# Quartered narrow products in a recurrent block, and a differential attention whose transposes and value products are set apart

## The chip, the core and the metric

The kernel runs on one core of one Trainium2 chip. The metric is the device time of the whole program in microseconds (us), as the median of several runs. TensorE (PE) multiplies, with weight loads (PEld) that overlap its products; VectorE (DVE), ScalarE (ACT) and GpSimd (POOL) do the elementwise work; SyncE (SP) issues nearly all DMA transfers. All data are float32.

## The reference

Two blocks in sequence over 256 tokens of 1024 features. The first has two layers of four attention branches, which the change doesn't touch. The second has two layers: differential attention and a mixture of experts; then a recurrent time mix (RWKV-7) and a mixture of experts. Its core, shortened:

```python
# differential attention: 8 heads, each with two softmax maps of 64 features
q, k, v = jnp.split(x @ w_qkv, 3, axis=-1)
s = einsum('bqhcd,bkhcd->bhcqk', q, k) * scale          # c = 0, 1
p = softmax(where(causal, s, -inf))
attn = p[:, :, 0] - lam_full * p[:, :, 1]
o = einsum('bhqk,bkhe->bqhe', attn, v)
o = o * rsqrt(mean(o * o) + eps) * subln_g * (1 - lambda_init)
out = o @ w_o

# recurrent time mix: 16 heads of 64; the parts that matter here
g = sigmoid(xg @ g1) @ g2                # g1: 1024 x 160, g2: 160 x 1024
y = wkv7_scan(r, decay, k, v, -kk, kk * a)
y = group_norm(y) * lnx_g + lnx_b
y = y + sum(r * k * r_k, -1, keepdims=True) * v          # "bon": one number per token and head
out = (y * g) @ w_o

# mixture of experts, after each: 32 experts, the best 2 of 8 in one group for each token
y = (silu(x @ w_gate[e]) * (x @ w_up[e])) @ w_down[e]
```

## The kernel before

The kernel has one hand-written program per engine: `tensor_program`, `vector_program`, `scalar_program`, `gpsimd_program`, `sync_program`. Each is a straight list of instructions in its own order. Engines wait for each other by name: the last instruction of a group counts a semaphore up and the name records the count (class `Done`); `wait_ge(*act("..."))` waits for it. Nothing reorders the lists, so an instruction that waits holds back all that is written behind it on that engine.

**PSUM.** Four tiles of 128 x 1024 serve as slots in rotation (class `Slots`, line 154). `take(name, *free)` gives the next slot that isn't held and returns the copies that must be done before it may be overwritten. A projection whose two parts are apart holds its slot in between.

**Weights.** Transfers of 2 MB go through four ring slots, and in expert stages through five more (four in the arena, one extra). SyncE issues them in order and waits, before each, for the product that frees its slot (`slot`, line 2816). The expert stage of one layer has 96 such transfers. Slots that the preceding stage uses are handed over as that stage ends: in attention when "da k1", "da v1", the value product and copies of unit (3,0), and "da out0" are done; in the recurrent block in the same manner.

**Differential attention** (`diff_attention`, line 775, and its counterparts in the vector and scalar programs). Queries, keys and values are projected in halves of 512 features: a half is 32 products of 128x256, or 16 of 128x512 for values. Attention goes over eight units (g, i): g is a pair of heads, i a tile of 128 queries, i = 1 (with 256 keys) before i = 0 (with 128). A unit passes through these steps: `score` on PE (4 products of 64 rows), score copy with mask and maximum on VectorE, four exponentials on ScalarE, normalisation and difference of the maps on VectorE, transposes on PE ("tr"), copy on ScalarE ("pt"), value product on PE ("pv"), copy on ScalarE ("o"). In `back(g, i)` transposes and value product stand one behind the other. After two pairs of heads the outputs are normed, transposed (`oT`) and multiplied by half of w_o (`out`, 16 products of 128x512 per token tile). `join` adds, norms, transposes and routes.

**Recurrent block** (`rwkv`, line 1145). In order on PE: k, the first low-rank products, r, "rw norm" (8 products with 32 columns each on four column groups), "rw g" (8 products of 128 columns and 8 of 32 columns, each with 256 elements), "rw kk0" and "rw kk2", "rw gt0" and "rw gt1" (for each token tile and half: a product over 128 rows and one over the remaining 32 rows, added in PSUM), "rw bon" (16 products of 128x128 weights with 2 elements, for the sums over each head), "rw v0", the pair products "N" and "D" (64x64 blocks), "rw v1", and the chunk algebra of 64x64 blocks ("sq", "ak", "inv", ...), of which some wait for masks on VectorE. "rw kk0" waits for VectorE's reciprocal ("rw ln"), "rw bon" for "rw rk". A float32 product shows as two records in the trace.

Of the kernel before, what the change touches and what calls it, by code (L numbers as in the profile page):

```python
# [153 lines left out]
class Slots:  # L154
# [6 lines left out]
    def restart(self):  # L161
        self.next, self.free, self.held = 0, [()] * len(self.tiles), set()
# [256 lines left out]
def tensor_program(t, m):  # L419
# [327 lines left out]
    def product(n, srcT, i, ks, *ready):  # L747

        name = f"{n} out{i}"
        if ks[0] == 0:  # L750
# [5 lines left out]
        for done in ready:  # L756
            t.wait_ge(*done)
        mm([(p[:, 512 * half:512 * half + 512], srcT[:, k, i * P:(i + 1) * P], wcols(m.w(f"{n} wo{half}"), KT, 512)[:, k, :],
             k == 0, k == KT - 1) for half in range(2) for k in ks], name if ks[-1] == KT - 1 else None)
# [15 lines left out]
    def diff_attention():  # L775
# [3 lines left out]
        def opened(n, part, *free):  # L779

            if part == 0:
                tile(n, *free)
                ps.held.add(ps.of[n])
                t.wait_ge(*m.w.landed(n))
            else:
                ps.held.discard(ps.of[n])
            return ps(n)

        def proj_qk(name, half, part):
            n = f"da {name}{half}"  # L790
            p = opened(n, part, (act, n))
            mm(proj_T(wcols(m.w(n), KT, 512), hT, KT, [(p[:, c * 256:(c + 1) * 256], slice(c * P, (c + 1) * P))
                                                       for c in (2 * part, 2 * part + 1)]), n if part else None)

        def proj_v(half, i):
            n = f"da v{half}"
            p = opened(n, i, (act, n))
# [3 lines left out]
                for k in range(KT)], n if i else None)  # L801
# [9 lines left out]
        def back(g, i):  # L811
# [22 lines left out]
        def out(i, half):  # L834
            product("da", d.oT, i, range(4 * half, 4 * half + 4), act(f"da oT{i}{half} out a"), dve(f"da oT{i}{half} out b"))
# [4 lines left out]
        for name in "qk":  # L840
            for part in range(2):
                proj_qk(name, 0, part)
# [302 lines left out]
    def rwkv():  # L1145
# [28 lines left out]
        lora2, g2a, g2b = c2[:, 0:1024], c2[:, 1024:2048], c2[0:32, 2048:3072]  # L1174
# [25 lines left out]
        lst += [(p[0:32, 256:512], lv[:, k, 256:288], r.xb[:, k, :], k == 0, k == 7) for k in range(KT)]  # L1200
# [65 lines left out]
        values(1)  # L1266
        for i in range(NT):
# [157 lines left out]
def vector_program(v, m):  # L1425
# [341 lines left out]
    def diff_attention():  # L1767
# [55 lines left out]
        squares(1, 0)  # L1823
        normed(1, 0)
        front(*units[4])
        squares(0, 0)
        back(*units[4])
        normed(0, 0)
        front(*units[5])
        oT_half(1, 0)  # L1830
        front(*units[6])
        back(*units[5])
        back(*units[6])
        front(*units[7])
        oT_half(0, 0)
        back(*units[7])
# [242 lines left out]
    def rwkv():  # L2079
# [59 lines left out]
        cp(r.bon, two(ps("rw bon"), 16), "rw bon")  # L2139
# [120 lines left out]
def scalar_program(s, m):  # L2260
# [201 lines left out]
    def diff_attention():  # L2462
# [26 lines left out]
        def back(g, i):  # L2489
            n = f"da{g}{i} "  # L2490
            s.wait_ge(*pe(n + "tr"))
            cp(d.PTb[i][:, 0:2 * P * (i + 1)], ps(n + "tr")[:, 0:2 * P * (i + 1)], n + "pt")
            s.wait_ge(*pe(n + "pv"))
# [20 lines left out]
        back(*units[0])  # L2514
        front(*units[2])
        back(*units[1])
        front(*units[3])
        qk_out("k", d.kT, 1)
        back(*units[2])
        rms(1, 0)  # L2520
        back(*units[3])
        front(*units[4])
        rms(0, 0)
        v_out(1)
        s.wait_ge(*dve("da sub"))
        oT_half(1, 0)
        back(*units[4])
        front(*units[5])
        front(*units[6])
        back(*units[5])  # L2530
        oT_half(0, 0)
        back(*units[6])
        front(*units[7])
        rms(1, 1)
        back(*units[7])
# [116 lines left out]
    def rwkv():  # L2652
# [35 lines left out]
        fn(sg[0:32, 1, :], p[0:32, 256:512], ACT.Sigmoid, "rw g out")  # L2688
# [81 lines left out]
def gpsimd_program(g, m):  # L2770
# [9 lines left out]
    for l in range(2):  # L2780
# [7 lines left out]
        if l == 0:  # L2788
# [7 lines left out]
            g.wait_ge(*dve("rw bon"))  # L2796
# [13 lines left out]
def sync_program(y, m):  # L2810
# [114 lines left out]
    for half in range(2):  # L2925
# [3 lines left out]
           (lambda s: s[0:32, 2048:3072], T["rw_g2_2"][0, 128:160]))  # L2929
# [159 lines left out]
```

## Time and profile before

| | us |
|---|---|
| median of 3 runs (2020.22 to 2021.73) | 2021.47 |
| the profiled execution | 2020.22 |
| its span | 2018.4 |
| PE busy | 1679.5 (83%) |
| PE weight loads busy | 1046.0 (52%) |
| DVE busy | 595.1 (29%) |
| ACT busy | 368.0 (18%) |
| POOL busy | 28.2 (1%) |
| DMA, mean | 266 GB/s, 536.64 MB |

Times below count from the span's start. The stages stand in this order: the first block to 637 us, differential attention to 791, experts to 1254, recurrent block to 1547, experts to the end. In a timeline row the columns are start, duration, engine, line, operation, written and read memory, tile shape (rows*columns of the array), operand shape and count; neighbouring instructions of one form are merged, and the bracket is idle time of the engine before them with what ended it. The program is the same in each run; a share of busy time says little where different stages have different limits.

### The profile page before, as it was taken

What the parts mean: (1) busy time and instruction counts of PE and PEld (TensorE: products, weight loads), DVE (VectorE), ACT (ScalarE), POOL (GpSimd) and SP (SyncE); (2) the same over time, 40 slices, a digit from 0 to 9 for tenths busy, and PEclk for the clock granted to TensorE, in tenths of its full rate; (3) what the DMA queues carried; (4) which work ended last, traced back from release to release, by engine and by line L of the source; (5) the groups of instructions that cost most, each with busy time, mean ns of one, the idle gap of its engine ahead of it and who ended that gap; (6) DMA issues with size and microseconds to landing.
All of it is one profiled execution on the core that took longest, in us unless ns stands there. A gap on an engine that the chain in (4) does not pass through costs nothing.

```text
span 2018.4 us, 28723 instructions
## 1 busy us (share of the span) xinstructions
PE 1679.5 (83%) x12454; PEld 1046.0 (52%) x12454; DVE 595.1 (29%) x1040; ACT 368.0 (18%) x727; POOL 28.2 (1%) x19
## 2 busy tenths in 40 slices
PE   9999999999999987856766797999887857765664
PEld 6888875888885844311222232767864322221211
DVE  1234221243221256211111123572365211201103
ACT  1343101343201241100000011231211100000001
POOL 0000000000000000000000000000300000000000
PEclk9999999999999997988787899989997999979977
DMA  8342344251454426999999997221244999999994
GB/s 372 105 157 79 151 174 167 83 158 64 158 202 182 167 84 267 428 426 427 427 427 427 426 418 335 105 84 55 77 197 187 428 427 425 427 427 426 428 427 204
DMA packets 48078, 536.64 MB, mean 266 GB/s; under 512 B 4484, under 2 KB 12932, under 8 KB 14888
## 3 DMA queue, kind: packets, MB, share of 16 engines
q1 hardware_dynamic: 46608, 527.88, 63.9%
q10 hardware_dynamic: 1304, 6.51, 0.8%
q8 instruction: 109, 1.79, 0.4%
q14 instruction: 57, 0.47, 0.1%
HBM read 533.32 MB, written 1.05 MB: 265 GB/s over the span
## 4 chain that ended last, share of the span: by engine, by line
PE 61%; DMA 32%; DVE 4%; ACT 2%; issue 1%; DVEq 0%; POOL 0%; ACTq 0%; POOLq 0%
PE ps L428 51%; DMA extra<-in_moe_w_gu 12%; DMA arena<-in_moe_w_gu 11%; PE ps L440 7%; DMA ring<-in_moe_w_gu 5%; DMA arena<-in_moe_w_down 4%; PE ps L446 3%; DVE x L1448 1%; ACT arena L2281 1%; DVE arena L1437 0%; DVE hb L1437 0%; DVE small L1471 0%; DVE arena L1452 0%; PE ps L435 0%; ACT arena L2277 0%
## 5 line engine op out<-in xcount | busy, mean ns | idle before, releaser
L428 PE MATMUL ps<-hT,ring 128*128 128x256 f32 (+1 forms) x1792 | 370.7, 368 | 0.0
L428 PEld LDWEIGHTS ps<-hT,ring 128*128 128x128 f32 (+1 forms) x1792 | 318.2, 186 | 44.7 <-issue 1.8
L440 PE MATMUL ps<-arena 128*32 128x512 f32 (+1 forms) x1348 | 203.3, 685 | 86.9 <-DMA arena<-in_moe_w_gu 67.1
L2281 ACT ACTIVATE arena<-ps 128x512 f32<-128x512 f32 (+4 forms) x146 | 93.8, 642 | 870.0 <-PE ps L440 501.6
L440 PE MATMUL ps<-ring,arena 128*32 128x512 f32 x1248 | 174.1, 688 | 93.0 <-DMA ring<-in_moe_w_gu 74.9
L1437 DVE TENSOR_TENSOR arena<-arena,ps 128x256 f32<-128x256 f32 (+2 forms) x78 | 41.1, 527 | 526.8 <-ACT arena L2277 442.2
L428 PE MATMUL ps<-arena 64*64 64x64 f32 (+8 forms) x2080 | 159.3, 293 | 36.1 <-ACT arena L2559 22.3
L440 PEld LDWEIGHTS ps<-arena 128*32 128x32 f32 (+1 forms) x1348 | 48.9, 125 | 224.7 <-DMA arena<-in_moe_w_gu 99.3
L428 PEld LDWEIGHTS ps<-arena 64*64 64x64 f32 (+3 forms) x2080 | 108.1, 154 | 86.0 <-ACT arena L2559 49.4
L440 PEld LDWEIGHTS ps<-ring,arena 128*32 128x32 f32 x1248 | 37.8, 118 | 204.9 <-DMA ring<-in_moe_w_gu 104.7
L428 PE MATMUL ps<-ring,hT 128*128 128x256 f32 (+3 forms) x512 | 140.1, 432 | 0.9 <-DVE hT L1460 0.9
L428 PE MATMUL ps<-arena,ring 128*128 128x256 f32 (+2 forms) x928 | 130.3, 315 | 5.2 <-DVE arena L1448 2.8
L428 PEld LDWEIGHTS ps<-arena,ring 128*128 128x128 f32 (+2 forms) x928 | 113.7, 169 | 20.1 <-DVE arena L1448 4.6
L428 PEld LDWEIGHTS ps<-ring,hT 128*128 128x128 f32 x512 | 92.0, 190 | 43.3 <-issue 28.7
L428 PE MATMUL ps<-ring,arena 64*64 64x64 f32 (+4 forms) x688 | 88.3, 347 | 7.2 <-ACT arena L2281 2.9
L2052 DVE TENSOR_TENSOR mT<-mT,ps 128x1024 f32<-128x1024 f32 x29 | 35.4, 1222 | 163.7 <-PE ps L428 163.7
L446 PEld LDWEIGHTS ps<-tcom,arena 128*128 128x128 f32 (+1 forms) x368 | 41.9, 143 | 64.0 <-issue 59.9
L446 PE MATMUL ps<-tcom,arena 128*128 128x128 f32 (+1 forms) x368 | 53.1, 281 | 24.6 <-ACT arena L2281 24.6
L428 PE MATMUL ps<-arena,x 128*128 128x128 f32 x512 | 70.5, 297 | 1.6 <-DVE arena L1437 1.6
L2277 ACT ACT_TABLE_LOAD x49 | 62.9, 1283 | 38.0 <-DVE arena L1460 21.5
L428 PEld LDWEIGHTS ps<-arena,x 128*128 128x128 f32 x512 | 67.8, 214 | 3.5 <-DVE arena L1437 1.8
L428 PEld LDWEIGHTS ps<-ring,arena 64*64 64x64 f32 (+3 forms) x688 | 41.1, 140 | 49.0 <-issue 40.2
(188 smaller groups left out, 1305.7 us busy)
## 6 DMA issues: line engine op xcount, KB each, us to landing
arena<-in_moe_w_gu SPq DMA_DIRECT2D x57, 2048.0 KB, 41.4
ring<-in_moe_w_gu SPq DMA_DIRECT2D x49, 2048.0 KB, 41.4
ring<-in_moe_w_down SPq DMA_DIRECT2D x35, 2048.0 KB, 41.4
arena<-in_moe_w_down SPq DMA_DIRECT2D x29, 2048.0 KB, 41.2
extra<-in_moe_w_gu SPq DMA_DIRECT2D x22, 2048.0 KB, 41.3
ring<-in_w_merge SPq DMA_DIRECT2D x16, 2048.0 KB, 8.4
ring<-in_w_in SPq DMA_DIRECT2D x9, 2048.0 KB, 7.2
ring<-in_attn_w_qkv SPq DMA_DIRECT2D x6, 2048.0 KB, 7.2
```

What stands on the lines that cost most here:

```text
L428: i = t.matmul(o, l, r, start=first, stop=last, skip_group_check=True)
L440: i = t.matmul(o, l, r, start=first, stop=last, skip_group_check=True)
L446: i = t.transpose(o, a, e)
L1437: v.tensor_tensor(o, a, b, op).then_inc(*dve.one(name))
L1448: v.scalar_tensor_tensor(out=o, in0=a, scalar=s, in1=b, op0=op0, op1=op1).then_inc(*dve.one(name))
L2052: v.tensor_tensor(acc[:, 0, :], acc[:, 0, :], psum[1], ADD).then_inc(*added(0, before, pr))
L2277: s.activation(o, a, f, **k).then_inc(*act.one(name))
L2281: s.activation(o, a, ACT.Copy).then_inc(*act.one(name))
```

## The change

1. *Slots.* A slot can be marked `late`: the next tile that would take it takes the following one, once.
2. *Differential attention.* `back` is split on PE and ACT into `turned` (transposes, copy) and `values` (value product, copy). Projections can be issued by quarters (q, k) or by parts of the sum (v), and output products by halves of the columns. The order is rewritten so that such a piece stands between the transposes and the value product of a unit. VectorE's and ScalarE's orders follow.
3. *"rw g".* The 8 products into 32 columns become 32 products of 64 elements: token quarter j goes to column group j. The sigmoid is taken of [128, 64] instead of [32, 256].
4. *"rw gt".* The rows 128 to 159 of g2 are loaded four times, to each 32-row group. Both tiles are taken first; four full products, then eight of 32 rows into 64 columns.
5. *"rw bon".* 8 products with the table "hnd32" as weights (32 columns, four column groups), 256 elements each. The sums arrive transposed, are copied by VectorE, transposed on PE by four transposes after "rw v1" (a new tile "rw bonT") and copied to `r.bon` by VectorE. GpSimd waits for "rw bonT".

```diff
-        while self.next % n in self.held:
+        while self.next % n in self.held | self.late:
+            if self.next % n not in self.held:
+                self.late.discard(self.next % n)
             self.next += 1
...
-        def back(g, i):
+        def turned(g, i):
             n = f"da{g}{i} "
             a = (d.Sb, d.S2)[g % 2][i][:, 0:2 * P * (i + 1)]
             p = tile(n + "tr", (act, n + "pt"))
             t.wait_ge(*dve(n + "a"))
             tr([(p[:, c * P:(c + 1) * P], a[:, c * P:(c + 1) * P], idn) for c in range(2 * (i + 1))], n + "tr")
+
+        def values(g, i):
+            n = f"da{g}{i} "
             p = tile(n + "pv", (act, n + "o"))
             t.wait_ge(*act(n + "pt"))
+            t.wait_ge(*act(f"da v{g // 2}"))
...
         score(*units[0])
-        proj_qk("q", 1, 0)
+        proj_qk("q", 1, 0, 1)
         score(*units[1])
-        proj_qk("q", 1, 1)
+        proj_qk("q", 1, 2, 3)
+        turned(*units[0])
         score(*units[2])
-        back(*units[0])
         proj_qk("k", 1, 0)
-        back(*units[1])
+        values(*units[0])
+        turned(*units[1])
+        proj_qk("k", 1, 1)
+        values(*units[1])
         score(*units[3])
-        proj_qk("k", 1, 1)
-        back(*units[2])
-        proj_v(1, 0)
+        proj_qk("k", 1, 2)
+        turned(*units[2])
+        proj_qk("k", 1, 3)
+        ps.late.add(ps.of["da k1"])
+        values(*units[2])
+        turned(*units[3])
         score(*units[4])
-        back(*units[3])
-        proj_v(1, 1)
+        proj_v(1, 0, range(4))
+        values(*units[3])
         score(*units[5])
+        proj_v(1, 0, range(4, KT))
+        proj_v(1, 1, range(4))
+        turned(*units[4])
+        score(*units[6])
+        proj_v(1, 1, range(4, KT))
         oT(1, 0)
-        back(*units[4])
-        score(*units[6])
-        out(1, 0)
-        back(*units[5])
         score(*units[7])
         oT(0, 0)
-        back(*units[6])
-        out(0, 0)
-        back(*units[7])
-        for i in (1, 0):
-            oT(i, 1)
-            out(i, 1)
+        turned(*units[5])
+        out(1, 0, (0,))
+        values(*units[4])
+        values(*units[5])
+        turned(*units[6])
+        out(1, 0, (1,))
+        values(*units[6])
+        turned(*units[7])
+        out(0, 0, (0,))
+        values(*units[7])
+        oT(1, 1)
+        out(0, 0, (1,))
+        oT(0, 1)
+        out(1, 1)
+        out(0, 1)
...
-        lst += [(p[0:32, 256:512], lv[:, k, 256:288], r.xb[:, k, :], k == 0, k == 7) for k in range(KT)]
+        lst += [(p[32 * j:32 * j + 32, 256:320], lv[:, k, 256:288], r.xb[:, k, 64 * j:64 * j + 64], k == 0, k == 7)
+                for k in range(KT) for j in range(4)]
...
-        for i in range(NT):
-            p = tile(f"rw gt{i}", (act, f"rw gt{i}"))
-            t.wait_ge(*act("rw g out"))
-            mm([(p[:, n * 512:(n + 1) * 512], a[:, i * P:(i + 1) * P], b[:, n * 512:(n + 1) * 512], first, not first)
-                for n in range(2) for a, b, first in ((sg[:, 0, :], g2a, True), (sg[0:32, 1, :], g2b, False))], f"rw gt{i}")
+        gts = [tile(f"rw gt{i}", (act, f"rw gt{i}")) for i in range(NT)]
+        t.wait_ge(*act("rw g out"))
+        mm([(gts[i][:, n * 512:(n + 1) * 512], sg[:, 0, i * P:(i + 1) * P], g2a[:, n * 512:(n + 1) * 512], True, False)
+            for i in range(NT) for n in range(2)])
+        mm([(gts[j // 2][64 * (j % 2):64 * (j % 2) + 64, n * 512:(n + 1) * 512], sg[32 * j:32 * j + 32, 1, 0:64],
+             g2b[32 * j:32 * j + 32, n * 512:(n + 1) * 512], False, True) for n in range(2) for j in range(4)], "rw gt0")
+        pe.name("rw gt1")
...
-        mm([(p[:, i * 512 + 2 * k:i * 512 + 2 * k + 2], r.xa[:, k, i * P:(i + 1) * P], tab["hnd"], True, True)
-            for i in range(NT) for k in range(KT)], "rw bon")
+        mm([(p[32 * (k % 4):32 * (k % 4) + 32, 512 * (k // 4):512 * (k // 4) + 256], tab["hnd32"], r.xa[:, k, :], True, True)
+            for k in range(KT)], "rw bon")
...
         values(1)
+        p = tile("rw bonT", (dve, "rw bonT"))
+        t.wait_ge(*dve("rw bon"))
+        tr([(p[:, (2 * i + f) * P:(2 * i + f + 1) * P], r.xx[:, 4 + f, i * P:(i + 1) * P], idn) for i in range(NT) for f in range(2)], "rw bonT")
...
# VectorE, behind "rw kk out" and behind the masks of N and D
-        cp(r.bon, two(ps("rw bon"), 16), "rw bon")
+        cp(xx[:, 4:6, :], two(ps("rw bon"), 256), "rw bon")
...
+        v.wait_ge(*pe("rw bonT"))
+        cp(r.bon.rearrange("p t (f q c) -> p (t f) q c", f=2, q=4),
+           ps("rw bonT")[:, 0:512].rearrange("p (g q n) -> p g q n", g=4, q=4)[:, :, :, 0:2], "rw bonT")
...
# ScalarE's new order in attention, from unit 0
+        turned(0); front(2); values(0); turned(1); values(1); front(3); turned(2); qk_out("k", d.kT, 1)
+        values(2); turned(3); rms(1, 0); values(3); front(4); rms(0, 0); front(5); turned(4); v_out(1)
+        oT_half(1, 0); front(6); turned(5); oT_half(0, 0); front(7); values(4); values(5); turned(6)
+        values(6); turned(7); rms(1, 1); values(7)
...
# SyncE, the last part of "rw lora2"
-           (lambda s: s[0:32, 2048:3072], T["rw_g2_2"][0, 128:160]))
+           *[((lambda j: lambda s: s[32 * j:32 * j + 32, 2048:3072])(j), T["rw_g2_2"][0, 128:160]) for j in range(4)])
```

(The block for ScalarE's order is shortened: numbers stand for `*units[n]`, and its lines are joined.)

## Rows read from the trace of the kernel before

**Rows 1.** The page, the chain that ended last by engine.
```profile
PE 61%; DMA 32%; DVE 4%; ACT 2%; issue 1%; DVEq 0%; POOL 0%; ACTq 0%; POOLq 0%
```

**Rows 2.** Busy time by stretches of 10 us: engines, clock, DMA share, GB/s.
```profile
790.00:800.00 10.00, 8.00 (x40) 7.87 (x41) 6.98 (x34) 1.01 (x3) 0.00 (x0) 0.54 0.00 0
...
1550.00:1560.00 10.00, 8.30 (x60) 6.54 (x64) 7.34 (x31) 1.20 (x2) 0.00 (x0) 0.82 0.00 1
```

**Rows 3.** SP's timeline (start, duration of issue); the page's DMA issues (median to landing).
```profile
803.96 0.33 SPq L2833 DMA_DIRECT2D extra<-in_moe_w_gu  x1
...
1559.69 0.33 SPq L2833 DMA_DIRECT2D extra<-in_moe_w_gu  x1
...
ring<-in_rw_w_rkv SPq DMA_DIRECT2D x6, 2048.0 KB, 7.9
```

**Rows 4.** PE's timeline in differential attention.
```profile
690.80 0.66 PE L446 MATMUL ps<-tcom,arena 128*128 128x128 f32 x4
692.23 1.13 PE L428 MATMUL ps<-arena 128*128 128x128 f32 x8 [0.78 <-ACT arena L2281]
...
765.47 7.10 PE L428 MATMUL ps<-ring,arena 128*128 128x512 f32 x16 [0.67 <-DVE arena L1442]
772.41 1.04 PE L446 MATMUL ps<-tcom,x 128*128 128x128 f32 x8
```

**Rows 5.** Timelines of ACT and DVE: v's copy, unit (3,1)'s first exponential, its difference.
```profile
729.62 1.02 ACT L2281 ACTIVATE arena<-ps 128x1024 f32<-128x1024 f32 x1 [0.30 <-PE ps L428]
...
738.52 0.51 ACT L2277 ACTIVATE arena<-arena,small 128x256 f32<-128x256 f32 x1
...
742.79 0.69 DVE L1437 TENSOR_TENSOR arena<-arena 128x512 f32<-128x512 f32 x1
```

**Rows 6.** PE's timeline in the recurrent block: norm, g, kk, gt, bon, v0, pairs, v1, sq.
```profile
1332.94 1.07 PE L428 MATMUL ps<-arena,tcom 128*32 128x256 f32 x16
...
1337.59 3.16 PEld L428 LDWEIGHTS ps<-mT,ring 128*32 128x32 f32 x16 [0.33 <-issue]
1341.16 1.16 PE L428 MATMUL ps<-arena,tcom 32*128 32x256 f32 x16
1342.25 8.50 PE L428 MATMUL ps<-ring,arena 128*128 128x512 f32 x16
...
1350.68 5.67 PE L428 MATMUL ps<-tcom,arena 128*128 128x2 f32 x32
...
1356.20 17.05 PE L428 MATMUL ps<-ring,hb 128*128 128x512 f32 x32
...
1373.18 3.96 PE L428 MATMUL ps<-arena 64*64 64x64 f32 x256
...
1377.08 14.00 PE L428 MATMUL ps<-ring,hb 128*128 128x512 f32 x32
...
1391.01 2.08 PE L428 MATMUL ps<-ring,arena 64*64 64x64 f32 x64
...
1400.86 0.14 PEld L428 LDWEIGHTS ps<-ring,arena 64*64 64x64 f32 x1
1400.91 0.22 PE L428 MATMUL ps<-ring,arena 64*64 64x64 f32 x1
```

**Rows 7.** DVE and SP beside it: reciprocal, "rw rk", "rw kk out", issue of v's weights.
```profile
1336.10 3.35 DVE L1456 RECIPROCAL arena<-arena 128x512 f32<-128x512 f32 x1 [1.33 <-ACT arena L2277]
...
1341.26 9.84 SPq L2833 DMA_DIRECT2D ring<-in_rw_w_rkv  x2
...
1345.02 4.13 DVE L1448 SCALAR_TENSOR_TENSOR arena<-arena,vec 128x256 f32<-128x256 f32 x8
...
1358.93 2.29 DVE L1448 SCALAR_TENSOR_TENSOR arena<-arena 128x2048 f32<-128x2048 f32 x1
```

**Rows 8.** Stretches of 1 us; the number before the last two is the granted clock.
```profile
1352.00:1353.00 1.00, 1.00 (x7) 1.00 (x7) 1.00 (x1) 0.00 (x0) 0.00 (x0) 0.58 0.49 131
...
1362.00:1363.00 1.00, 1.00 (x3) 0.42 (x2) 0.00 (x0) 0.00 (x0) 0.00 (x0) 0.80 0.00 0
```

More of the change, by code:

```diff
@@ L745, in final_norm, with product @@
         tr([(p[:, k * P:(k + 1) * P], x[:, i, k * P:(k + 1) * P], idn) for k in range(KT)], f"fn{i}")
-    def product(n, srcT, i, ks, *ready):
+    def product(n, srcT, i, ks, *ready, halves=range(2)):
         name = f"{n} out{i}"
-        if ks[0] == 0:
+        if ks[0] == 0 and halves[0] == 0:
             tile(name, (dve, f"{n} ln{i}"))
@@ L758, in product @@
         mm([(p[:, 512 * half:512 * half + 512], srcT[:, k, i * P:(i + 1) * P], wcols(m.w(f"{n} wo{half}"), KT, 512)[:, k, :],
-             k == 0, k == KT - 1) for half in range(2) for k in ks], name if ks[-1] == KT - 1 else None)
+             k == 0, k == KT - 1) for half in halves for k in ks], name if ks[-1] == KT - 1 and halves[-1] == 1 else None)
     def join(n, l, tiles):
@@ L777, in diff_attention, with opened @@
         units = [(g, i) for g in range(4) for i in (1, 0)]
-        def opened(n, part, *free):
-            if part == 0:
+        def opened(n, first, last, *free):
+            if first:
                 tile(n, *free)
@@ L784, in opened, with proj_qk, proj_v @@
                 t.wait_ge(*m.w.landed(n))
-            else:
+            if last:
                 ps.held.discard(ps.of[n])
             return ps(n)
-        def proj_qk(name, half, part):
+        def proj_qk(name, half, *cs):
             n = f"da {name}{half}"
[L791 to L795, printed above, removed]
+            p = opened(n, cs[0] == 0, cs[-1] == 3, (act, n))
+            mm(proj_T(wcols(m.w(n), KT, 512), hT, KT, [(p[:, c * 256:(c + 1) * 256], slice(c * P, (c + 1) * P)) for c in cs]),
+               n if cs[-1] == 3 else None)
+        def proj_v(half, i, ks=range(KT)):
             n = f"da v{half}"
-            p = opened(n, i, (act, n))
+            done = i == 1 and ks[-1] == KT - 1
+            p = opened(n, i == 0 and ks[0] == 0, done, (act, n))
             t.wait_ge(*act(f"fn{i} out a"))
@@ L800, in proj_v @@
             mm([(p[:, i * 512:(i + 1) * 512], hT[:, k, i * P:(i + 1) * P], wcols(m.w(n), KT, 512)[:, k, :], k == 0, k == KT - 1)
-                for k in range(KT)], n if i else None)
+                for k in ks], n if done else None)
         def score(g, i):
@@ L832, in oT, with out @@
                 for k in range(4)], name)
-        def out(i, half):
-            product("da", d.oT, i, range(4 * half, 4 * half + 4), act(f"da oT{i}{half} out a"), dve(f"da oT{i}{half} out b"))
+        def out(i, half, halves=range(2)):
+            product("da", d.oT, i, range(4 * half, 4 * half + 4), act(f"da oT{i}{half} out a"), dve(f"da oT{i}{half} out b"), halves=halves)
         proj_v(0, 0)
@@ L1823, in diff_attention @@
         squares(1, 0)
+        front(*units[4])
         normed(1, 0)
-        front(*units[4])
         squares(0, 0)
+        front(*units[5])
         back(*units[4])
         normed(0, 0)
-        front(*units[5])
+        back(*units[5])
+        front(*units[6])
         oT_half(1, 0)
-        front(*units[6])
-        back(*units[5])
-        back(*units[6])
         front(*units[7])
         oT_half(0, 0)
+        back(*units[6])
         back(*units[7])
@@ L2513, in diff_attention @@
         qk_out("q", d.qT, 1)
-        back(*units[0])
+        turned(*units[0])
         front(*units[2])
-        back(*units[1])
+        values(*units[0])
+        turned(*units[1])
+        values(*units[1])
         front(*units[3])
+        turned(*units[2])
         qk_out("k", d.kT, 1)
-        back(*units[2])
+        values(*units[2])
+        turned(*units[3])
         rms(1, 0)
-        back(*units[3])
+        values(*units[3])
         front(*units[4])
         rms(0, 0)
+        front(*units[5])
+        turned(*units[4])
         v_out(1)
@@ L2526, in diff_attention @@
         oT_half(1, 0)
-        back(*units[4])
-        front(*units[5])
         front(*units[6])
-        back(*units[5])
+        turned(*units[5])
         oT_half(0, 0)
-        back(*units[6])
         front(*units[7])
+        values(*units[4])
+        values(*units[5])
+        turned(*units[6])
+        values(*units[6])
+        turned(*units[7])
         rms(1, 1)
-        back(*units[7])
+        values(*units[7])
         oT_half(1, 1)
@@ L2795, in gpsimd_program @@
             r = m.rw
[L2796 removed]
+            g.wait_ge(*dve("rw bonT"))
             g.wait_ge(*act("rw v1"))
```

13 lines of the change are left out of this document (7 added, 6 removed).

## The prediction

> **What bounds the kernel now.** I read the chain that ended last first: TensorE (PE) holds 61% of it and DMA 32% [rows 1]. So no single resource bounds the kernel, and each changed stage has to be asked what it hands on. Next, the busy time by stretches of time: DMA is empty just before each expert stage (790 to 800 us and 1550 to 1560 us) [rows 2]. The issue queue says why: every buffer is already filled, and the next transfer leaves at 803.96 and 1559.69, when the first expert products release one [rows 3]. The expert stream is therefore anchored to PE's arrival, not to an earlier transfer. Time saved on PE in front of either expert stage moves everything behind it by the same amount. That is the first step of the forecast: savings count once each, at full size.
>
> **Differential attention (690 to 772 us).** In PE's timeline the column in brackets is idle time. The transposes of a block start at 690.80 and its value product at 692.23, after ScalarE's copy: 0.78 idle. The four transposes themselves last 4 x 0.11, from eight in 1.04 less a pipeline end (the row of 772.41) [rows 4], so 1.43 - 0.44 = 0.99 us pass with nothing issued, 0.2 more than the bracket, which counts a modelled pipeline end as busy. Such brackets stand 12 times from 692.23 to 765.47 (0.78, 0.56, 1.11, 0.78, 0.57, 1.11, 0.96, 0.56, 0.91, 0.57, 0.67, 0.67): 9.25 us, plus 12 x 0.2 = 11.6 us (first and last of them) [rows 4]. Three kinds: transposes to value product; a full slot of PSUM waiting for a projection's copy (two of 1.11); transposed outputs to the last products (two of 0.67). The change removes no instruction here: it puts a quarter projection, half a value projection or half an output product between each producer and its consumer. The shortest such piece is 3.4 us, against a copy of 0.4 to 1.0 us, so all of the first kind is covered; "late" makes the next tile skip the slot whose copy has just begun, which covers the second; both oT's now precede two products of 7 us, which covers the third.
>
> What is late next: the chain through the other engines for unit (3,1). Behind the last value projection ScalarE queues its copy (1.02), the scaled copy of oT (0.5, an estimate: half as much data), then the exponentials; from the first of those to the end of VectorE's difference are 743.48 - 738.52 = 4.96 us [rows 5]. With releases that is 6.8 us. PE has in that time two oT's (0.9), a score (0.6), two transposes (0.2), half an output product (3.4) and two value products (1.5) = 6.6. So there 0.2 us stay, some 0.3 each at two oT places, and more boundaries between pieces: some 14, of which I put 0.05 each. Kept: 11.6 - 0.8 - 0.7 = **10.1 us**. Bounds: 11.6 (nothing stays) and 5 (at half the places a new wait of the old size stands instead). The join behind it (second output tile, norm, routing) has the same order and length.
>
> **Recurrent block (1333 to 1391 us).** Step by step:
> - g's narrow product: 8 products into 32 columns take 3.16 us of weight loads in sequence (the row of 1337.59) [rows 6]. They become 32 products of 64 elements over four column groups. Nearest rows: 256 records (two make a product) of 64x64 in 3.96 us, 15.5 ns each [rows 6], so 64 records take 1.0 us; one at a time at the full rate they take 3.5, as before (rival 4 goes beyond). I take 1.2. PE would be ready at 1338.8, but the next product waits for VectorE's reciprocal, which ends at 1336.10 + 3.35 = 1339.45 [rows 7]. It starts at 1339.6 instead of 1341.16: 1.55 us gained; the rest of the 2.2 is lost to this wait.
> - gt: eight full and eight 32-row products alternate, 1342.25 to 1350.68, 8.43 us [rows 6]. After: 8 records of 512 elements in full height at 0.44 each (14.00 / 32, v1's row), 3.5 us; then eight 32x64 products on four row groups, four at a time, 2 x 0.87 = 1.7; two changes of tile shape, an estimate of 0.2 each from 8.43 - 16 x 0.44 over eight changes: 5.6 us. The bound on the far side is eight in sequence, 7.0 instead of 1.7. Start 1340.8, end 1346.4.
> - bon waits for VectorE: its eight operations of 4.13 us in all (1345.02 to 1349.15) follow the kk products, so they end 1.5 earlier, at 1347.65 [rows 7]. So PE idles 1.3 us; this, not PE, is last now.
> - bon: 32 products of 2 columns are weight loads alone, 5.67 us [rows 6]. After, 8 products in the very form of "rw norm": 16 records in 1.07 us. The first v product starts at 1348.8 instead of 1356.20: **7.4 us**.
> - [...] If the clock stays, **3.05 us** more. I take that: the narrow stretch shrinks from 18 to 10 us and its emptiest part is gone. Bounds 0 and 3.05.
> - Added: four transposes after v1, 4 x 0.11 = **-0.45**; their copy (some 0.2 on VectorE) stands before masks that wait for PE anyway; the copy of bon, 512 instead of 32 columns (an estimate of 0.7, the VectorE row of that width in [rows 5]) ends near 1359.6, before v0 ends at 1362.7; three more small transfers of lora2, issued at 1241 and needed at 1301. The extra tile moves each PSUM slot by one; the tile four back has been copied by then in each case, as each product takes 1 to 2 us and each copy 1.
> - v0's weights are issued when g releases the slot (1341.26 [rows 7], then 1338.9); such a transfer takes 7.9 us [rows 3], so 1346.8, 2.0 us before the need.
> - "kk out" ends at 1358.93 + 2.29 = 1361.2, then 1.5 earlier, 1359.7; the first pair product needs it at 1362.7. Hidden by 3 us.
> Sum: 7.4 + 3.05 - 0.45 = **10.0 us**, bounds 4 and 11.
>
> [...] Pairs of the gt products sit in different row groups and write one PSUM bank. The trace has that case: the products at 1391.01 go diagonally, both halves into one bank, 64 records in 2.08 us, 33 ns each, where one at a time would need 55 (an eighth of v1's 0.44) [rows 6]. [...]
>
> **The sum.** The profiled execution took 2020.22 us (span 2018.4 and 1.8 around it), 1.25 under the median of 2021.47. 2020.2 - 10.1 - 10.0 = 2000.1; against the median 2001.3. Forecast 2001 us.
>
> **Rivals.**
> 1. *The clock falls all the same* (PE still idles 1.3 us between half-filled products). For it: it fell there before. Against: bon now fills all four column groups. Then v0 keeps its 3.05, and bon lengthens by 1: 2005 us.
> 2. *A new wait takes the old one's place in attention.* Unit (3,1)'s chain has no slack, and each microsecond that ScalarE's order adds there or at the second oT goes straight to PE. At the bound of 5 us: 2006 us. Against it: every other consumer has 3.4 us of cover.
> 3. *The stream of experts does not move*: its time is set by transfers issued before. Then 2021, no change. Against it: the empty DMA in rows 2.
> 4. *Slower: weight loads of g's quarters do not overlap.* If a load into one column group waits until the product in flight on the same 128 rows is out, each of 64 records costs its whole latency, 0.22 for a 64-element product and 0.14 for its load [rows 6], 0.36 us: 23.0 instead of 1.2. The first 0.8 us of that hide behind the reciprocal: 2001 + 21 = 2022 us; over 0.33 us a record the whole change is lost. Against it: "rw norm" has 16 records of 0.22 us each (256 elements, half of v1's) done in 1.07 us on four column groups, which is possible only if loads pass under products [rows 6]. The 64-element form itself isn't shown. [...]
>
> **Numbers.** Forecast as worked out 0.68 (1997 to 2003.5), clock 0.12, new waits 0.12, stream fixed 0.04, slower 0.04. The range 1997 to 2008 leaves out the last two and little more. Within 0.2% (4 us, about what a measurement of this kernel tells from nothing) 0.04; slower 0.04; faster 0.92.
>
> **What would show it.** In attention: brackets of PE between 690 and 762 that sum to under 2 us; out0's end near 762. In the recurrent block: g's 64 narrow records in 1 to 1.7 us; gt in 5.6; bon starting right behind VectorE's last multiplication; clock 1.00 throughout and both v products at 13.9 us; pair products 10.5 us nearer to the block's start. Both expert stages as long as before, within 1 us, with DMA still empty before them. Wrong if the second bracket sum stays above 5 us, if a record of g's quarters takes over 50 ns, or if the expert stages lengthen.

## The result, and the profile after

| | before | after |
|---|---|---|
| median of 3 runs, us | 2021.47 | 2007.26 (2005.98 to 2010.28) |
| ratio | | 0.9934, 95% interval 0.9912 to 0.9957 |
| the profiled execution, its span | 2020.22, 2018.4 | 2007.26, 2005.5 |

The change is faster by 0.66%. It gave 13.0 us between the two profiled executions where the sum had 20.1. The chain by engine is divided as before, PE 61% and DMA 32% [rows 1].

Both changed stages did nearly what the sum said. Differential attention, PE's timeline of the changed kernel (start, duration, engine, line, operation, memory, tile, operands, count, idle before it):
```profile
747.48 13.90 PE L430 MATMUL ps<-ring,arena 128*128 128x512 f32 x32
761.21 1.04 PE L448 MATMUL ps<-tcom,x 128*128 128x128 f32 x8
763.13 1.95 PE L430 MATMUL ps<-rw,hT 128*128 128x36 f32 x16 [0.88 <-DVE hT L1488]
```
Against [rows 4]: not one of the twelve brackets is left between 687 and 761 us, and the transposes behind the last output product start at 761.21 instead of 772.41. The last bracket is in the join. SP's timeline shows that the expert stream moved with it, in both expert stages:
```profile
792.80 0.33 SPq L2875 DMA_DIRECT2D extra<-in_moe_w_gu  x1
...
1546.29 0.33 SPq L2875 DMA_DIRECT2D extra<-in_moe_w_gu  x1
```
The first transfer that a released buffer lets go leaves 11.2 us earlier in the first expert stage and 13.4 in the second [rows 3]. DMA is still empty before both, 0.00 and 0.06 busy against [rows 2] (stretches of 10 us; behind the engines stand the granted clock, the share of DMA and GB/s):
```profile
780.00:790.00 10.00, 8.97 (x46) 8.60 (x46) 6.51 (x30) 1.20 (x4) 0.00 (x0) 0.59 0.00 0
...
1530.00:1540.00 10.00, 5.79 (x26) 5.69 (x27) 6.89 (x36) 0.41 (x2) 0.00 (x0) 0.50 0.06 26
```
The recurrent block, PE's and PEld's timelines: norm, g's narrow weight loads, kk, gt, bon, v0, pairs, v1, the bonus's transposes, sq.
```profile
1327.99 1.07 PE L430 MATMUL ps<-arena,tcom 128*32 128x256 f32 x16
...
1334.65 1.27 PE L430 MATMUL ps<-arena,tcom 32*128 32x256 f32 x16 [0.91 <-DVE arena L1484]
1335.85 5.58 PE L430 MATMUL ps<-ring,arena 128*128 128x512 f32 x24
1342.78 1.07 PE L430 MATMUL ps<-arena,tcom 128*32 128x256 f32 x16 [1.35 <-DVE arena L1476]
1343.78 14.00 PE L430 MATMUL ps<-ring,hb 128*128 128x512 f32 x32
1357.71 3.60 PE L430 MATMUL ps<-arena 64*64 64x64 f32 x228
1362.21 0.68 PE L430 MATMUL ps<-arena 64*64 64x64 f32 x28 [0.91 <-issue]
1362.83 14.00 PE L430 MATMUL ps<-ring,hb 128*128 128x512 f32 x32
1376.66 0.60 PE L448 MATMUL ps<-tcom,arena 128*128 128x128 f32 x4
1377.19 2.08 PE L430 MATMUL ps<-ring,arena 64*64 64x64 f32 x64
...
1332.64 0.94 PEld L430 LDWEIGHTS ps<-mT,ring 128*32 128x32 f32 x64 [0.33 <-issue]
```
Counted from "rw norm" (1332.94 before [rows 6], 1327.99 now), v0 starts 7.5 us earlier and both v products take 14.00 us. What is new is the idle inside the pairs. It ends in "issue": nothing that the profile shows was missing.

So 11.2 us arrive in the first expert stage, but "rw norm" stands only 4.95 us earlier. Between them 6.2 us were lost. Most of it is in one place, the chain of waits of the changed kernel (start, duration, what), then of the kernel before:
```profile
1189.30 1.13 PE ps L430 x4
...
1191.29 0.11 issue
1191.40 2.77 PE ps L437 x20
1194.17 2.34 issue
1196.51 4.89 PE ps L437 x26
...
1207.93 7.00 PE ps L442 x64
```
```profile
1200.12 1.13 PE ps L428 x4
...
1202.11 0.42 issue
1202.53 5.36 PE ps L435 x48
...
1213.99 7.00 PE ps L440 x64
```
10.8 us ahead at the first line, 6.1 at the last. The 48 records (24 products; the expectations below call each record a product) are the first of the "rare" case of expert pair 14, to whose code PE jumps: it lies at the program's end and is the same in both kernels. In the changed one PE stands still after 20 of them, with no data and no buffer missing, and the clock falls behind that idle:
```profile
1194.00:1196.00 2.00, 0.17 (x2) 1.00 1.04 434
...
1198.00:1200.00 2.00, 2.00 (x16) 0.50 0.98 418
```
(PE busy, granted clock, DMA share, GB/s.) The page's row for the queue that feeds instructions suggested what it waits for:
```profile
q8 instruction: 108, 1.77, 0.4%
```
108 transfers of 16 KB each. How many instructions that is can be estimated from the trace of the kernel before: to 637 us it has 6404 records of PE and PEld (3202 each) and 25 of these transfers, 256 records to one, and from 1303 to 1547 us 7775 records and 30 transfers, 259 to one. So 16 KB are some 256 instructions. In the changed kernel the queue has none between 1189 and 1194 and one between 1194 and 1196, in the idle. The change adds 3 instructions to PE's program ahead of the first expert stage and 91 ahead of the code to which it jumps.

### The profile page after: what moved, and what is told of

Same layout as the page of the kernel before. It is cut to its first block, busy times and chain, and to the rows that moved or that the text cites. A ratio compares the mean times of both kernels' runs of the same rounds, so it can differ in the third digit from the quotient of the medians.

```text
span 2005.5 us, 28819 instructions
## 1 busy us (share of the span) xinstructions
PE 1673.0 (83%) x12498; PEld 1039.1 (52%) x12498; DVE 595.8 (30%) x1041; ACT 367.9 (18%) x727; POOL 28.2 (1%) x19
## 3 DMA queue, kind: packets, MB, share of 16 engines
q8 instruction: 108, 1.77, 0.4%
## 4 chain that ended last, share of the span: by engine, by line
PE 61%; DMA 32%; DVE 4%; ACT 1%; issue 1%; DVEq 0%; POOL 0%; ACTq 0%; POOLq 0%
PE ps L430 51%; DMA arena<-in_moe_w_gu 27%; PE ps L442 7%; DMA ring<-in_moe_w_gu 5%; PE ps L448 3%; DVE x L1476 1%; DVE arena L1465 1%; ACT arena L2312 0%; DVE arena L1476 0%; PE ps L437 0%; DVE small L1499 0%; ACT arena L2308 0%; DVE hT L1488 0%; DVE hb L1465 0%; DVE arena L1480 0%
```

## Experiments

Every experiment ran beside the kernel before; ratios are to it. Where a kernel has waits that are long satisfied as filling, two of them make one instruction of the program: by the pages, 330 waits add 165 instructions in experiment 1 (28984 for 28819) and 182 add 91 in 2 (28814 for 28723). Nothing of the computation is left out in any.

**1 and 2. The place of the code, at the program's end.** Ahead of `rare0()`:
```
+    for _ in range(330):           # in 2, on the kernel before: 182
+        t.wait_ge(*pool("zeros"))
     rare0()
     rare1()
```
The expectations below count in blocks of 256 instructions and 16 KB: the size is that of the queue's rows above, the number is the estimate behind them. Where such a block begins no trace shows; the places named in them are my reckoning, and so is what the jump fetches.

> The changed kernel with 330 waits that are satisfied long before (165 instructions of the compiled program, no work) put ahead of the code of TensorE's rarely taken expert blocks, at the end of its program, so that these blocks lie at the same place within a block of 256 instructions (16 KB, the size of one transfer of the instruction queue) as they do in the kernel before. Theory, instruction fetch: the changed kernel gave back 4.8 us in the first expert stage because at the jump into pair 14's rare block only some 40 instructions were left in the 16 KB that the jump fetched (some 135 in the kernel before); with the old alignment the 2.34 us idle ahead of the products at L437 falls to about 0.4 us, TensorE's clock doesn't fall behind it, and the time is 4.8 us less: about 2002.4 us, ratio to before 0.9906. Rival, an earlier start: the stage lost because it starts 11 us earlier against its expert stream or its routing, whatever the place of the code; the time stays at 2007.3 us (0.9934) and the 2.3 us idle stays.

Measured: 2008.63 us, 0.9939 [0.9926, 0.9953]. By its time alone the rival would have won. But the trace has no idle at the 48 records, the chain of waits:
```profile
1190.17 0.35 issue
1190.53 5.36 PE ps L437 x48
```
From there to the last products everything is 5 to 6 us ahead of the changed kernel, but from the start of VectorE's last two operations to the end of the span pass 11.7 us, not 6.1. PE walks through the filling there, which cost what the place had given.

> The kernel before with 182 satisfied waits (91 instructions, no work) ahead of the rare blocks' code, so that they lie within a block of 256 instructions as in the changed kernel; nothing else is different. Instruction fetch: the first expert stage gets a 2.3 us idle at pair 14's rare block with a slower clock behind it, 4.8 us in all, and the time is about 2026 us (1.0024). Earlier start: nothing starts at another time, so 2021.5 us (1.000).

Measured: 2030.94 us, 1.0039 [1.0025, 1.0053]. Nothing but the place of code was changed, and the idle appears:
```profile
1201.89 2.77 PE ps L435 x20
1204.66 3.86 issue
1208.52 4.79 PE ps L435 x26
```
The chain is 5.8 us behind once this block is done (1219.83 for 1213.99), and the filling costs 1.9 at the program's end. Of the rest 1.6 go in the next pair, whose 32 records take 5.33 us instead of 3.68 at a clock of 0.50; what remains wasn't followed.

**3 and 4. Each part alone**, the hunks of attention, and those of the recurrent block.

> The attention part of the change alone on the kernel before; this moves the rare blocks' code by 3 instructions only. Instruction fetch: attention's gain arrives whole, 10.8 us and no loss in the first expert stage: about 2010.7 us (0.9947). Earlier start: the expert stage starts 11 us earlier as in the changed kernel and so loses the same 5 to 6 us: about 2016 us (0.9973).

Measured: 2009.46 us, 0.9943 [0.993, 0.9957]. Attention's gain comes out whole at the end: the 48 records have 0.11 us before them and no idle in them. An earlier start of the stage costs nothing. Its chain:
```profile
1189.76 5.36 PE ps L437 x48
```

> The recurrent part of the change alone; it moves the rare blocks' code by 88 instructions. Instruction fetch: 8.9 us gained at the first square product, 4.8 us lost in the first expert stage although that stage starts when it did before: about 2017.4 us (0.998). Earlier start: the first expert stage is as before, the gain is the recurrent block's 8.2 to 8.9 us: about 2013 us (0.9958).

Measured: 2018.8 us, 0.9987 [0.9978, 0.9996]. The idle is there (20 records, then 2.11 us) in a stage that starts when it did before; behind it the kernel is 3.9 us late (1217.93 for 1213.99), and 5.1 at "rw norm". So the recurrent part, which starts the pairs 10.5 us nearer to "rw norm" here too, is worth 2.3 us in all when it is made alone: it shifts code that runs 130 us ahead of it.

**5. The place again, with filling that isn't executed.** In the "any" block of pair 0:
```
                     with t.bass.body(N + "any", valid_engines=[t.engine]):
                         back = t.mark_branch_hint_location()
+                        for _ in range(330 if (l, pr) == (0, 0) else 0):
+                            t.wait_ge(*pool("zeros"))
                         any_number(pr, before)
```


> The changed kernel with the same 165 instructions as in the first experiment, but in a block that this input never takes (the 'any' block of pair 0 of the first expert stage), so that they shift the code behind them and are not executed: the rare block of pair 14 begins at place 46 of its block of 256 instructions, as in the kernel before (137 in the changed kernel). Instruction fetch: everything up to the last product is as in the first experiment's trace, about 5 us ahead of the changed kernel, and the 5.5 us that TensorE needed at the program's end to walk through the waits are gone: 2002 us (0.9904). Rival, the time is fixed by something at the end: 2007 to 2008 us (0.9935) again.

Measured: 2001.45 us, 0.9912 [0.9899, 0.9926], span 1997.6. That is 19.0 us under the kernel before beside it (2020.48), where the forecast's sum was 20.1 and the changed kernel gave 14.2 between the medians; it is a better kernel than the changed one (12 below, in the same way: 0.9942 [0.9929, 0.9956]).

**7 and 8. The two halves of the recurrent part**, on attention's, with filling in the "any" block so that the rare blocks lie as in 3, within two instructions.

> The attention part and the bonus of the recurrent part (products on row-and-column quarters, transposes behind the v half), with the gate's products as before; the rare blocks lie where the third experiment (attention alone, 2009.5 us) has them. My reckoning, clock term with the bonus: the v products start 4.4 us earlier, TensorE's clock stays at its upper level through them (3.05 us), the transposes cost 0.45 us: 7.0 us less, about 2002.5 us (0.9908), granted clock in the v products 1.0. Rival, the clock is kept by the gate's products being shorter: the clock falls here all the same and the gain is 4 us, about 2005.5 us (0.992).

> The attention part and the gate's products (g in quarters, gt with its 32-row part on two column halves), with the bonus as before; rare blocks placed as in the third experiment. My reckoning: the gate's part ends 3.0 us earlier, the bonus after it takes as long as before and the clock falls behind it as before: 3 us less, about 2006.5 us (0.9928). Rival, the clock is kept by the gate's part: 3 us more, about 2003.5 us (0.9913).

Measured: 2005.12 us, 0.9919 [0.9906, 0.9933], and 2009.51, 0.9946 [0.9933, 0.996]. PE's timeline with the bonus (7):
```profile
1324.08 1.07 PE L430 MATMUL ps<-arena,tcom 128*32 128x256 f32 x16
...
1342.82 14.00 PE L430 MATMUL ps<-ring,hb 128*128 128x512 f32 x32
...
1360.09 1.73 PE L430 MATMUL ps<-arena 64*64 64x64 f32 x100 [0.79 <-issue]
```
and with the gate (8), with a stretch of it behind:
```profile
1321.95 1.07 PE L430 MATMUL ps<-arena,tcom 128*32 128x256 f32 x16
...
1336.74 6.25 PE L430 MATMUL ps<-tcom,arena 128*128 128x2 f32 x32 [1.35 <-DVE arena L1475]
1342.85 16.42 PE L430 MATMUL ps<-ring,hb 128*128 128x512 f32 x32
...
1363.79 0.92 PE L430 MATMUL ps<-arena 64*64 64x64 f32 x44 [1.23 <-issue]
...
1340.00:1345.00 5.00, 5.00 (x18) 0.50 0.39 161
```
The clock belongs to the bonus: with the new one v0 takes 14.00 us in all 14 traces, with the old one 16.42 here, 16.49 in experiment 3, 16.25 in 2 and 17.05 before, in part at the lower level: in each of the four the granted clock is 0.50 over v0's first 3 us. v0 starts 18.7 us behind "rw norm" with the bonus, 20.9 with the gate, 15.8 with both (5), 22.2 with neither (3).

So the gate alone gains 1.3 us, not 3: its part does end 2.95 us sooner, but the clock falls 0.8 us after the start of the old bonus, which takes 6.25 instead of 4.58 us. Whether the shorter products bring the clock down sooner isn't shown: in the trace of the kernel before, without them, the old bonus takes 5.67 us and v0 17.05, together as long as here (22.7), against 21.1 in 2 and 3. An idle in the pairs of 1.23 us takes the rest back: nothing is left. With the bonus alone 3.4 us are gained ahead of v0 (4.4 expected) and 2.5 in it (3.05), less 0.8 in the pairs. With both 6.4 and 2.5 us.

**6, 9 and 13 to 16. How the idle depends on the place.** The kernel of 5 with other numbers of waits. 13 to 16 are one run each, beside one of the kernel before of 2023.37 us.

> The changed kernel with 73 instructions in the untaken block: pair 14's rare block now begins at place 210 of 256, so that the products run out after the first few and not after 20. Instruction fetch: the next 16 KB are asked for at the jump and come at the same time after it whatever the place, so the products go on some 5.2 us after the jump as in the changed kernel; the idle before them grows from 2.34 to about 4.7 us, and the time to about 2009.5 us (0.9945). If the fetch is asked for only when the block's end is reached, the idle stays at 2.3 us and comes earlier: 2007.3 us (0.9934). If place doesn't matter, the same 2007.3 us with the idle after 20 products.

> The changed kernel with 30 instructions in the untaken block. The idle in the changed kernel comes after 20 products, some 46 instructions behind the jump, so its rare block begins about 46 instructions ahead of a 16 KB boundary (at place 210 of 256; places in the earlier expectations were counted from another zero, and the sixth experiment's block began at 27 and not close to an end, which is why it had no idle). Here it begins at place 240, 16 instructions ahead of the boundary. Instruction fetch, the next 16 KB coming at a fixed time after the jump (5.2 us in the changed kernel): 4 to 6 products, then 4.5 us idle where the changed kernel has 2.34, and about 2.2 us more in all: 2009.5 us (0.9945). Rival, the fetch begins only when the boundary is reached: idle 2.3 us after 4 to 6 products, 2007.3 us.

> The changed kernel's rare blocks 60 instructions earlier within their 16 KB (196 instructions in the untaken block). A boundary some 46 instructions behind the jump in the changed kernel is then 106 behind it, reached after about 50 products, 5.6 us after the jump, when the next 16 KB are there: no idle in the 48 products. If the idle belongs to one instruction or one time: 2.3 to 3.6 us after 20 products.

> 24 instructions earlier. Boundary: 70 instructions behind the jump, an idle of about 1 to 1.5 us after some 32 products. Fixed instruction or time: 2.3 to 3.6 us after 20 products.

> 10 instructions later. Boundary: 36 instructions behind the jump, an idle of about 2.9 us (more where two transfers of instructions collide) after some 15 products. Fixed: after 20 products.

> 20 instructions later. Boundary: 26 instructions behind the jump, an idle of about 3.5 us after some 10 products, unless what spared the kernel with 16 left begins here: then none.

| rare code against the changed kernel | records, then idle | time, us |
|---|---|---|
| 91 earlier (5) | none | 2001.45, 0.9912 [0.9899, 0.9926] |
| 60 earlier (13) | 35, 0.37 | 2004.81, one run |
| 24 earlier (14) | 20, 1.78 | 2005.15, one run |
| 0 (changed kernel; 12) | 20, 2.34; 20, 3.57 | 2007.26; 2009.69 |
| 10 later (15) | 16, 2.79 | 2008.91, one run |
| 20 later (16) | none | 1999.08, one run |
| 30 later (9) | none | 2002.69, 0.9906 [0.9892, 0.9919] |
| 73 later (6) | none | 2005.15, 0.9929 [0.9915, 0.9942] |

PE's timelines of 13, 14, 15 and 9, one row or two of each:
```profile
1195.23 1.49 PE L437 MATMUL ps<-arena 128*32 128x512 f32 x11 [0.37 <-issue]
```
```profile
1194.89 3.20 PE L437 MATMUL ps<-arena 128*32 128x512 f32 x26 [1.78 <-issue]
```
```profile
1191.22 1.92 PE L437 MATMUL ps<-arena 128*32 128x512 f32 x16 [0.30 <-issue]
1195.93 3.64 PE L437 MATMUL ps<-arena 128*32 128x512 f32 x32 [2.79 <-issue]
```
```profile
1190.33 5.36 PE L437 MATMUL ps<-arena 128*32 128x512 f32 x48
```
The times hold more than this idle: 5, 6 and 9 have none and differ by up to 3.7 us (see 10 and 11). In the five traces with an idle and a single transfer beside it (4, 13, 14, 15 and the changed kernel's first) the products go on 4.5 to 5.1 us after the block's first one. The later the code, the longer is the idle, and mostly the fewer records come before it. That fits instructions that come at a fixed time after the jump, and a supply that ends at an address.

The instruction queue shows the time. In all 18 traces one transfer starts 3.3 to 4.0 us ahead of the block's first record and the next 2.0 to 2.8 us behind it, whatever the place. In the five traces just named the products go on 2.3 to 2.5 us after the start of this second one.

Two things don't fit the places that I had reckoned: 24 and 0 both stop after 20 records, and 20 or 30 later, where I expected the worst, nothing stops. My expectation of 6 and 9 was wrong in that, and of 6 also in the place itself. The third transfer points at where the boundary lies: it starts 9.6 us behind the block's first record with the code 10 later, and 15.2, 14.8, 12.3 and 9.3 us behind it with the code 20, 30, 73 and 165 later (165 later is 91 earlier). Such a jump between 10 and 20 fits a transfer that begins there: the code 20 or 30 later would lie not just ahead of a boundary but just behind one, with nearly a whole transfer to run on. By this count some 80 instructions are left in 13 and 44 in 14, near to the 35 and 20 records at which they stop. But 20 would be left in the changed kernel and 10 in 15, and they run 20 and 16 records. Why they run so far is open.

**10 and 11. The pairs' idle.** The kernel of 5 with filling also in the common case of pair 14, over which this input jumps, so that the recurrent block's code moves by 192 and 128 instructions.
```
             with t.bass.body(N + "common", valid_engines=[t.engine]):
+                for _ in range(384 if (l, pr) == (0, 14) else 0):   # in 11: 256
+                    t.wait_ge(*pool("zeros"))
                 up_to_cap(pr, pe.n)
```


> The fifth experiment's kernel (rare blocks where the kernel before has them) with another 192 instructions in a block of the main line that this input jumps over (the common case of pair 14), so that all the code of the recurrent block lies 192 instructions further; the rare blocks are kept in place. Instruction fetch: the N/D pairs (some 500 instructions at 129 in a us) now cross a boundary once near their middle and once behind their end, so the 0.9 to 1.2 us idle in them is gone; the idles in the later 64x64 products move but still sum to 6 to 8 us. About 1 us less than the fifth experiment's 2001.5: 2000.5 us (0.991 to 0.9905). Rival, the pairs stall for another reason (the bank, the clock): the idle stays after 276 records of the v products and pairs.

> The same with 128 instructions in the jumped-over block. Instruction fetch: the pairs cross two boundaries (about 80 and 336 instructions in), the second 2 us behind the first, so an idle of about 1.2 us stays in them, but after about 64 products fewer than in the fifth experiment. 2001.5 us (0.9912). Rival as before: the idle stays after the same product.

Measured: 2004.01 us, 0.9913 [0.99, 0.9927], and 2005.1, 0.9922 [0.9909, 0.9936]. PE's timelines, the pairs of 5, 10 and 11:
```profile
1351.32 3.60 PE L430 MATMUL ps<-arena 64*64 64x64 f32 x228
1356.15 0.68 PE L430 MATMUL ps<-arena 64*64 64x64 f32 x28 [1.24 <-issue]
```
```profile
1355.20 3.96 PE L430 MATMUL ps<-arena 64*64 64x64 f32 x256
```
```profile
1351.36 2.77 PE L430 MATMUL ps<-arena 64*64 64x64 f32 x170
1355.26 1.50 PE L430 MATMUL ps<-arena 64*64 64x64 f32 x86 [1.12 <-issue]
```
The idle is gone in 10, and in 11 it comes 58 records sooner for 128 instructions (64 expected): here the plain boundary holds. Experiments 7 and 8 agree to the record. With the 256 instructions to a transfer estimated above, i.e. 128 records and their weight loads, 7 has 56 records less ahead of the pairs and should have its idle after 228 + 56 - 128 = 156; 8 has 16 more and should have it after 228 - 16 = 212; their traces have it there. By the same count the kernel before, 2 and 3 meet a boundary after 140 and 10 after some 132 to 138, and none of the four has an idle. The instruction queue tells them apart: in these four a transfer starts 1.8 to 5.0 us ahead of the pairs' first record, in the 14 traces with an idle 1.0 to 2.8 us behind it, and there the pairs go on 2.1 to 2.7 us after its start.

Both times miss what I expected by 3.5 us. In 10 the 0.55 us idle in pair 15, whose code the filling also moves, and the lower clock behind it (0.54 from 1234 to 1237 us; 32 records take 5.38 us, 3.77 in 5) make up most of 3.6 us lost ahead of "rw norm", more than the pairs gave back. In 11 "sq" stands where it does in 5; what comes behind it wasn't followed. The later 64x64 products have the like of the pairs' idle all along: the "issue" pieces over 0.3 us of the chain from 1330 to 1560 us sum to 6.8 us before, 8.4 changed, 7.4 in 5, 6.4 in 10 and 8.7 in 11. But with this code in the very place of 5 they sum to 9.1 in 6, 10.0 in 9 and 7.7 to 9.7 in 13 to 16, so these runs don't tell which place is best for the whole block.

**12. The changed kernel again.**

> The changed kernel itself, once more, beside the kernels above: its 2007.3 us (0.9934) and the 2.34 us idle after 20 products of pair 14 come again, or the idle differs from one execution to the next and isn't a matter of the place of the code.

Measured: 2009.69 us, 0.9942 [0.9929, 0.9956]. The idle is back after the same record, and longer. Its chain, and the instruction queue from 1192.8 to 1195.1 us:
```profile
1190.52 2.77 PE ps L437 x20
1193.29 3.57 issue
1196.87 4.73 PE ps L437 x26
```
```profile
q8 instruction: 2, 0.03, 10.4%
```
Two transfers of instructions at once, where the changed kernel's first trace has one between 1194 and 1196; here the products go on 6.4 us after the block's first. Experiment 2, with 6.6 us, has two as well, in its 3.86 us idle. In both the products go on 4.0 to 4.1 us after the start of the first of the two.

## Why the prediction was right in the stages and wrong in the sum

- **Differential attention, 10.1 us forecast:** 10.8. All twelve brackets went, and the places where I kept 0.2 and 0.3 us show none. No new wait: rival 2 is out, and experiment 3 has the gain whole (0.9943).
- **g, kk, gt:** g's 64 narrow weight loads take 0.94 us (1.2 forecast), 15 ns each; kk waits for the reciprocal, as the sum had it; gt takes 5.58 us of 5.6. Rival 4 is out. (The prediction calls records products in two places: gt before has four full and four 32-row products, bon sixteen of two columns. Its sums go by records and hold.)
- **gt's pairs in one PSUM bank** (the same 512 columns, different halves of the partitions): the 5.58 us measured leave 1.7 to 2.1 for the eight 32x64 products beside 3.5 for the full ones. Two at a time instead of four, at two records of 0.44 each, they would have taken 3.5 and gt 7.4, an estimate from [rows 6]; the trace doesn't have that.
- **bon:** waits 1.35 us for VectorE (1.3 forecast), takes 1.07; v0 starts 7.5 us earlier (7.4).
- **Clock, 3.05 us:** the term is v0's 17.05 us before less v1's 14.00 [rows 6]; the granted clock was 0.58 in 1352 to 1353 and 0.80 in 1362 to 1363 [rows 8], and 0.50 between them. Now it is 1.00 throughout (1330 to 1360 us), and v0 takes 14.00. That the bonus holds it is shown by 7 and 8; rival 1 is out. The old v0 varies from 16.25 to 17.05 us over four traces, so the gain is 2.25 to 3.05. The transposes cost 0.53 (0.45).
- **The stage's sum, 10.0:** 8.9 at "sq". The 1.1 are the pairs' idle, 0.91 us, and what surrounds it. The forecast took the pairs at their old duration; that code had moved too (10 and 11).
- **The failed step** is the first one: "savings count once each, at full size", with its test "both expert stages as long as before, within 1 us". The stream did move with PE, so the reason I gave was right. But the first expert stage is 6.2 us longer: 4.8 at the jump of pair 14 (2.34 idle, the rest at the lower clock), 1.1 behind it, 0.3 ahead of it. I had asked only what data and buffers PE waits for. That 91 instructions ahead of a jump's target are a change to that stage as well was in no term and no rival; a stall at the jump stood in the chain before (0.42 us of "issue"), but not in my rows.
- **The balance** of the profiled execution: -20.1 forecast, +6.2 in the first expert stage, +1.1 in the pairs, +1.0 from "sq" to the end, -1.1 for attention's surplus and its 0.4 us earlier start: -12.9, measured -13.0. With the rare code where it lay before, the same change is 19.0 us faster than the kernel before (2001.45 us), 1.1 short of the sum. The median of 2007.26 us lies at the upper edge of the range of 1997 to 2008 (as a ratio 0.9934, where 2008 is 0.9933). That it is so near is luck: the lost 6 us stand in none of the rivals, and the case that got 0.68, up to 2003.5 us, didn't come.

## To carry to other kernels

A change moves all code behind it, and in these traces TensorE's instructions come in pieces of 16 KB (1.77 MB in 108 transfers): where a jump is taken or where small products follow each other fast, look for idle that ends in "issue", in the profile before as well. When a gain of one stage is lost in an untouched one, shift the code with filling that isn't executed, before you look for a cause in the data; and judge two variants only with the jump targets in the same place, or the place is part of what you compare. Test two halves of a change together as well as apart: the gate's products alone were worth nothing, and 2.5 us at "sq" on top of the bonus, where the clock no longer fell.

## What the runs showed of the hardware

- After the jump to pair 14's rare code TensorE stood still for 0.4 to 3.9 us in seven traces, 16 to 35 records behind the target, and not at all in the others, by the place of that code. A transfer of 16 KB follows the jump with or without idle (none from 1187.5 to 1192.5 us in experiment 5, which jumps at 1189.7, and one from 1192.5 to 1194.5).
- The transfers of instructions are 16 KB each (1.77 MB in 108), some 256 instructions (an estimate from 6404 records in 25 of them to 637 us before). At the jump to pair 14's rare code the target's first instructions were at hand: the jump itself cost at most 0.4 us, and one transfer had started 3.3 to 4.0 us ahead of the target's first record. That the late one, which starts 2.0 to 2.8 us behind the first record, is the next block fits all of this; no trace names what a transfer holds.
- Where 64x64 products follow each other at 15.5 ns a record, PE stood still for 0.8 to 1.5 us in 14 of 18 traces, and went on 2.1 to 2.7 us after the start of a transfer of instructions.
- With the bonus in two-column products the granted clock falls to 0.50 while TensorE counts as fully busy (before, 1.4 us after the bonus's start [rows 8]; in experiment 8, whose last row covers the bonus's end and v0's start, 0.8 us after it and behind an idle of 1.35).
- 165 instructions that only check satisfied semaphores cost 5.6 us at the program's end, where they are executed; 91 cost 1.9 (experiments 1 and 2).
